# Every second unit of three attentions normalised on ScalarE instead of VectorE

## The chip, the cores and the metric

One core of one Trainium2 chip runs the whole program. The metric is the device time of one execution in microseconds (us); lower is better. The kernel before takes 2779.63 us, the median of three runs (2774.55 to 2781.0).

A core has TensorE (matrix products and transposes), VectorE, ScalarE, GpSimd, and SyncE, which issues most transfers. Each runs its own list of instructions in order; they meet at semaphores. In the profile they are PE (PEld for its weight loads), DVE, ACT, POOL and SP. SBUF is the on-chip memory, PSUM the banks that TensorE writes.

## The reference

Two transformer blocks on 512 tokens of width 1024. The first has a forgetting attention beside a linear recurrence and then a mixture of 16 experts; the second has a neighbourhood attention beside a grouped attention and then a mixture of 32 experts. All three attentions have 8 heads of width 64. What they share is this:

```
def gqa_attend(q, k, v):
    s = jnp.einsum('btkgd,bskd->bkgts', q, k)
    p = jax.nn.softmax(s.astype(jnp.float32), axis=-1).astype(q.dtype)
    return jnp.einsum('bkgts,bskd->btkgd', p, v)
```

The forgetting attention is causal (128, 256, 384 and 512 keys for the four blocks of 128 queries) and adds a difference of cumulated logarithms. The neighbourhood attention sees 256 context keys and two or three blocks of 128 near keys (512, 640, 640, 512 in all) and adds a table of biases. The grouped attention sees 768 keys in every block.

## The kernel before, in words

All three attentions call one function, `attend`. They are called "fa" (forgetting), "na" (neighbourhood) and "gq" (grouped). A **unit** is one head and one block of 128 queries, so there are 32 units in each attention, four to a head. `attend` writes the lists of TensorE, ScalarE and VectorE out by hand, in **steps** u = 0, 1, 2, ...; nothing reorders them afterwards. A unit passes through these operations:

- `score(u)` on TensorE (L978): logits into one of two PSUM areas, for even and odd units.
- `find_max(u)` on VectorE (L1076): the negated row maximum. In na the bias is added first (L1072).
- `exp(u)` on ScalarE (L1033): exponent and row sum in one pass, from PSUM into one of three SBUF tiles `probs` (two halves of `sb_rows`, and `sb_pair`). The sum is read out by a short second instruction.
- `invert(u)` on VectorE (L1083): the reciprocal of the row sum.
- `scale(u)` on VectorE (L1088): the unit's probabilities times that reciprocal, in place.
- `turn_probs(u)` on TensorE (L964): transposes of 128x128 blocks into a PSUM bank, up to four blocks to a bank. There are two such banks in turn; each transposed group waits till VectorE has read the group before the last (`split`).
- `rounded` on ScalarE (L1024) and `rest` on VectorE (L1065): the transposed probabilities as a rounded part and a remainder.
- `mix` on TensorE (L1003 to L1005): the product with the values, in two halves over two steps for each pair of units.

At step u TensorE does `score(u)`, `turn_probs(u-2)`, a half of `mix`; ScalarE does `rounded(u-2)`, `exp(u)`; VectorE does `find_max(u)`, `invert(u-1)`, `scale(u-1)`, `rest(u-2)`. Once in a head there are extras. The next head's queries are split in two parts: in fa and na by `q_hi` on ScalarE (L1192, L3071) and `q_lo` on VectorE (L1197, L3076); in gq by four more transposes, called the late group, with `rounded` and `rest` of their own. The finished head leaves PSUM through ScalarE (L1059, at a step that divides by four) and in na and gq also through VectorE (L1114, one step later). In fa and na some steps also split keys or values.

The three attentions are stages between barriers of all engines, so nothing of the stage behind one starts before its slowest engine is done.

Of the kernel before, what the change touches and what calls it, by code (L numbers as in the profile page):

```python
# [20 lines left out]
ALU = mybir.AluOpType  # L21
ACT = mybir.ActivationFunctionType
# [57 lines left out]
def sems(nc, ctx, prefix, *names):  # L80
    return namedtuple("Semaphores", names)(*[nc.alloc_semaphore(name=f"{prefix}_{n}") for n in names])
# [823 lines left out]
def attend(nc, k, name, spec, probs, turned, make, first=(), ahead=()):  # L905

    HEADS, TILES = NH, TT
    NU = HEADS * TILES
# [28 lines left out]

    logits = k.psum[:, 0:4, :].rearrange("p (b a) n -> p b (a n)", b=2)
    with stage(nc) as ctx:
        s = sems(nc, ctx, name, "scored", "biased", "max_ready", "exp_done", "inverted", "scaled", "turned", "rounded",  # L940
                 "split", "mixed", "out_hi", "out_lo")
        hooks = make(nc, ctx)
        neg_max, total, inverse = k.small[:, 0:2], k.small[:, 8:12], k.small[:, 16:20]
# [14 lines left out]
        @block.tensor  # L958
        def _(pe):
            def fill(m, srcs):  # L960
                if m >= 2:
                    pe.wait_ge(s.split, m - 1)
                for i, src in enumerate(srcs):
                    ins = pe.transpose(k.psum[:, 4 + m % 2, i * P:(i + 1) * P], src, k.ident[:])  # L964
                ins.then_inc(s.turned, 1)

            def score(u):
                h, t = u // TILES, u % TILES
                if t == 0:
                    hooks.queries_ready(pe, h)  # L970
                if u in needed:
                    pe.wait_ge(s.split, needed[u])
                if u == 0 and first:
                    pe.wait_ge(s.split, len(first))
                if u >= 2:
                    pe.wait_ge(s.exp_done, u - 1)
                for cols, lhs, rhs, start, stop in spec.products(h, t):
                    ins = pe.matmul(logits[:, u % 2, cols], lhs, rhs, start=start, stop=stop)  # L978
                ins.then_inc(s.scored, 1)

            def turn_probs(u):
                pe.wait_ge(s.scaled, u + 1)
                for i, (g0, g1) in enumerate(parts(u)):
                    fill(at["p", u, i], [probs[u % 3][:, g * P:(g + 1) * P] for g in range(g0, g1)])

            def mix(pair, half):
                h = pair // 2
                last = 2 * pair + 1
                if half == 0:
                    pe.wait_ge(s.split, at["p", last, len(parts(last)) - 1] + 1)  # L990
                    if pair == 0:
                        hooks.values_ready(pe)
                    if pair % 2 == 0 and h >= 2:
                        pe.wait_ge(s.out_hi, h - 1)
                        if spec.splits:
                            pe.wait_ge(s.out_lo, h - 1)
                entries = spec.mix(h, pair % 2)
                middle = (len(entries) + 1) // 2
                for n in (range(middle) if half == 0 else range(middle, len(entries))):
                    v_hi, v_lo, slot, e0, e1 = entries[n]  # L1000
                    dst = k.psum[:, 6 + h % 2, 256 * (pair % 2) + e0 * P:256 * (pair % 2) + e1 * P]
                    p_hi, p_lo = (x[:, pair % 2, slot, e0 * P:e1 * P] for x in (hi, lo))
                    pe.matmul(dst, v_hi, p_hi, start=n == 0, stop=False)  # L1003
                    pe.matmul(dst, v_hi, p_lo, start=False, stop=False)
                    ins = pe.matmul(dst, v_lo, p_hi, start=False, stop=n == len(entries) - 1)  # L1005
                ins.then_inc(s.mixed, 1)

            for m, group in enumerate(first):
                fill(m, group["src"])
            for u in range(STEPS):  # L1010
                if u < NU:
                    score(u)
                if 2 <= u <= NU + 1:
                    turn_probs(u - 2)
                if mixing(u) is not None:
                    mix(*mixing(u))
                for i, group in enumerate(spec.late.get(u, ())):
                    fill(at["l", u, i], group["src"])

        @block.scalar  # L1020
        def _(act):
            def rounded(m, dst, src):
                act.wait_ge(s.turned, m + 1)
                act.activation(dst, src, ACT.Copy).then_inc(s.rounded, 1)  # L1024

            def exp(u):
                act.wait_ge(s.max_ready, u + 1)
                if u >= 3:
                    act.wait_ge(s.turned, at["p", u - 3, len(parts(u - 3)) - 1] + 1)
                if u >= 4:  # L1030
                    act.wait_ge(s.inverted, u - 3)
                n = spec.n(u % TILES)
                act.activation(probs[u % 3][:, 0:n], logits[:, u % 2, 0:n], ACT.Exp, bias=neg_max[:, u % 2:u % 2 + 1],  # L1033
                               accum_out=total[:, u % 4:u % 4 + 1]).then_inc(s.exp_done, 1)

            hooks.act(act)
            for m, group in enumerate(first):
                rounded(m, group["hi"], bank(m, group["hi"].shape[-1]))
            for u in range(STEPS):
                if 2 <= u <= NU + 1:  # L1040
                    v = u - 2
                    if v >= 4 and v % 2 == 0:
                        act.wait_ge(s.mixed, v - 2)
                    for i, (g0, g1) in enumerate(parts(v)):
                        m = at["p", v, i]
                        dst = hi[:, (v // 2) % 2, g0:g1, (v % 2) * P:(v % 2 + 1) * P]
                        rounded(m, dst, bank(m, (g1 - g0) * P).rearrange("p (g n) -> p g n", n=P))
                if u < NU:
                    exp(u)
                for i, group in enumerate(spec.late.get(u, ())):  # L1050
                    if group["after"]:
                        act.wait_ge(s.scored, group["after"])
                    rounded(at["l", u, i], group["hi"], bank(at["l", u, i], group["hi"].shape[-1]))
                hooks.act_step(act, u, s)
                if leaving(u) is not None:
                    h = leaving(u)
                    act.wait_ge(s.mixed, 4 * h + 4)
                    dst, rows = spec.out(h)[0], spec.out(h)[2]
                    act.activation(dst, k.psum[rows, 6 + h % 2, :], ACT.Copy).then_inc(s.out_hi, 1)  # L1059

        @block.vector
        def _(dve):
# [16 lines left out]
            def invert(u):  # L1079
                dve.wait_ge(s.exp_done, u + 1)  # L1080
                if u >= 4:
                    dve.wait_ge(s.scaled, u - 3)
                dve.reciprocal(inverse[:, u % 4:u % 4 + 1], total[:, u % 4:u % 4 + 1]).then_inc(s.inverted, 1)  # L1083

            def scale(u):
                part = probs[u % 3][:, 0:spec.n(u % TILES)]
                dve.wait_ge(s.inverted, u + 1)
                dve.tensor_scalar(part, part, inverse[:, u % 4:u % 4 + 1], None, ALU.mult).then_inc(s.scaled, 1)  # L1088

            hooks.dve(dve)  # L1090
            for m, group in enumerate(first):
# [2 lines left out]
            for u in range(STEPS):  # L1094
                if u < NU:
                    find_max(u)
                if 1 <= u <= NU:
                    invert(u - 1)
                    scale(u - 1)
                if 2 <= u <= NU + 1:  # L1100
                    v = u - 2
                    for i, (g0, g1) in enumerate(parts(v)):
                        m = at["p", v, i]
                        dst, half = (x[:, (v // 2) % 2, g0:g1, (v % 2) * P:(v % 2 + 1) * P] for x in (lo, hi))
                        rest(m, dst, bank(m, (g1 - g0) * P).rearrange("p (g n) -> p g n", n=P), half)
                for i, group in enumerate(spec.late.get(u, ())):
                    m, rows = at["l", u, i], group["rows"]
                    rest(m, group["lo"], k.psum[rows, 4 + m % 2, 0:group["lo"].shape[-1]], group["hi"][rows])
                hooks.dve_step(dve, u, s)
                if spec.splits and leaving(u - 1) is not None:  # L1110
                    h = leaving(u - 1)
                    out_hi, out_lo, rows = spec.out(h)
                    dve.wait_ge(s.out_hi, h + 1)
                    dve.tensor_tensor(out_lo, k.psum[rows, 6 + h % 2, :], out_hi.bitcast(F32), ALU.subtract).then_inc(s.out_lo, 1)  # L1114
# [2360 lines left out]
```

## Time and profile before

The profiled execution took 2780.48 us, its span 2778.7 us.

| engine | busy us | share of the span |
|---|---|---|
| PE | 2509.2 | 90% |
| PEld | 2018.0 | 73% |
| DVE | 2171.2 | 78% |
| ACT | 1600.8 | 58% |
| POOL | 473.3 | 17% |

Most of this is the two mixtures of experts. The attentions are three short stretches: fa from about 248 to 324 us, na from 1064 to 1182, gq from 1183 to 1301. In a timeline a row has the start, the duration, the engine, the line and the operation, the tile written and those read, the shapes, the count of instructions merged, and in brackets how long the engine had been idle and what ended that. An instruction's duration can overlap the next one's start by a little, so what counts for the pace is the distance of two starts.

### The profile page before, as it was taken

The numbers are of one execution on the slowest core, as the hardware profiler recorded it, in microseconds if no ns is written. First come the engines' busy times: TensorE is split into PE (matmuls) and PEld (weight loads), VectorE is DVE, ScalarE is ACT, GpSimd is POOL, SyncE is SP. The second block draws the span as 40 slices with busy tenths as digits, with TensorE's granted clock in tenths as the row PEclk, the third lists the DMA queues.
The fourth block names the chain that finished last, engine by engine and source line by source line (L and its number), as shares of the span: only waits on it lengthen the run. The fifth ranks groups of instructions, "written<-read, shape, count | busy, mean of one in ns | idle before, by whom it ended". The sixth has DMA issues, their size and how long they took to land. (4 is left out here: it accounts for less than half of the span.)

```text
span 2778.7 us, 35256 instructions
## 1 busy us (share of the span) xinstructions
PE 2509.2 (90%) x11844; PEld 2018.0 (73%) x11844; DVE 2171.2 (78%) x2098; ACT 1600.8 (58%) x1495; POOL 473.3 (17%) x330
## 2 busy tenths in 40 slices
PE   7987786999979997878968999999999999999994
PEld 6843665777768885767755888788888878888883
DVE  6777765999963426877666999999999999999995
ACT  3224634777745324555215777777777777777773
POOL 1212001222200000000011222222222222222220
PEclk9998977999989998989967999999999999999997
DMA  9765216999963420020226999999999999999995
GB/s 328 255 210 187 58 46 216 352 366 381 381 245 97 142 77 1 1 92 31 101 101 219 351 365 362 374 369 365 363 362 360 356 360 358 371 374 367 364 361 176
DMA packets 252415, 711.54 MB, mean 256 GB/s; under 512 B 35002, under 2 KB 68041, under 8 KB 250095
## 3 DMA queue, kind: packets, MB, share of 16 engines
q1 hardware_dynamic: 226132, 640.27, 62.8%
q0 software_dynamic: 22240, 59.81, 7.8%
q10 hardware_dynamic: 3968, 10.49, 1.0%
q8 instruction: 44, 0.72, 0.1%
q14 instruction: 31, 0.25, 0.0%
HBM read 691.55 MB, written 41.49 MB: 264 GB/s over the span
## 5 line engine op out<-in xcount | busy, mean ns | idle before, releaser
L51 PE MATMUL psum_all<-sb_ring_r,sb_arena_r 128*128 128x512 f32 (+1 forms) x2352 | 909.1, 387 | 0.0
L159 DVE TENSOR_TENSOR sb_ring_r<-sb_ring,sb_hi_ring_r 128x2048 fp32r<-128x2048 f32 x285 | 644.3, 2285 | 140.7 <-ACT sb_hi_ring_r L150 134.4
L159 DVE TENSOR_TENSOR sb_ring_r<-sb_ring,sb_arena_r 128x2048 fp32r<-128x2048 f32 x258 | 582.4, 2285 | 51.4 <-ACT sb_arena_r L150 51.2
L150 ACT ACTIVATE sb_arena_r<-sb_ring 128x2048 fp32r<-128x2048 f32 x258 | 485.1, 1911 | 216.6 <-DMA sb_ring<-in_w_gu_dram 206.7
L150 ACT ACTIVATE sb_hi_ring_r<-sb_ring 128x2048 fp32r<-128x2048 f32 x285 | 540.8, 1914 | 83.1 <-DMA sb_ring<-in_w_gu_dram 33.9
L51 PEld LDWEIGHTS psum_all<-sb_ring_r,sb_arena_r 128*128 128x128 f32 x2352 | 448.2, 191 | 90.3
L50 PE MATMUL psum_all<-sb_hi_ring_r,sb_arena_r 128*128 128x512 f32 (+1 forms) x1304 | 498.0, 382 | 15.3 <-DVE sb_ring_r L159 5.2
L52 PE MATMUL psum_all<-sb_hi_ring_r,sb_arena_r 128*128 128x512 f32 (+1 forms) x1304 | 493.6, 379 | 0.0
L50 PE MATMUL psum_all<-sb_arena_r 128*128 128x512 f32 x1064 | 430.5, 405 | 7.2 <-DVE sb_arena_r L2324 2.5
L52 PE MATMUL psum_all<-sb_arena_r 128*128 128x512 f32 x1080 | 427.9, 396 | 0.0
L50 PEld LDWEIGHTS psum_all<-sb_hi_ring_r,sb_arena_r 128*128 128x128 f32 x1304 | 248.3, 190 | 70.5 <-issue 10.2
L52 PEld LDWEIGHTS psum_all<-sb_hi_ring_r,sb_arena_r 128*128 128x128 f32 x1304 | 248.1, 190 | 50.2
L50 PEld LDWEIGHTS psum_all<-sb_arena_r 128*128 128x128 f32 x1064 | 201.1, 189 | 67.4 <-DVE sb_ring_r L159 25.0
L52 PEld LDWEIGHTS psum_all<-sb_arena_r 128*128 128x128 f32 x1080 | 205.0, 190 | 47.8
L2093 POOL DMA_INDIRECT y_dram<-sb_arena x34 | 87.1, 2563 | 837.0 <-ACT sb_arena L2257 837.0
L50 PE MATMUL psum_all<-sb_arena_r,sb_hi_ring_r 128*128 128x512 f32 (+1 forms) x440 | 178.2, 405 | 23.8 <-DVE sb_hi_ring_r L787 10.4
L51 PE MATMUL psum_all<-sb_arena_r,sb_hi_ring_r 128*128 128x512 f32 (+1 forms) x440 | 176.7, 401 | 0.0
L2076 POOL COPY sb_arena<-sb_ids 128x1 int32 (+1 forms) x54 | 149.3, 2765 | 35.8 <-DMA y_dram<-sb_arena 22.9
L52 PE MATMUL psum_all<-sb_arena_r,sb_ring_r 128*128 128x512 f32 x384 | 152.5, 397 | 0.0
L50 PEld LDWEIGHTS psum_all<-sb_arena_r,sb_hi_ring_r 128*128 128x128 f32 (+1 forms) x440 | 84.1, 191 | 46.2 <-DVE sb_hi_ring_r L787 10.6
L2081 POOL DMA_INDIRECT sb_arena<-xn_dram,sb_arena x54 | 97.2, 1800 | 64.3 <-POOL sb_arena L2076 37.2
L2319 DVE TENSOR_TENSOR sb_arena_r<-psum_all,sb_arena_r 128x1024 fp32r<-128x1024 f32 x54 | 65.6, 1215 | 51.2 <-ACT sb_arena_r L2233 51.2
(475 smaller groups left out, 3241.9 us busy)
## 6 DMA issues: line engine op xcount, KB each, us to landing
sb_ring<-in_w_gu_dram SPq DMA_DIRECT2D x272, 1024.0 KB, 7.0
sb_ring<-in_w_dn_dram SPq DMA_DIRECT2D x136, 1024.0 KB, 9.4
sb_ring<-in_w_e_gate_dram SPq DMA_DIRECT2D x36, 1024.0 KB, 7.8
sb_ring<-in_w_e_up_dram SPq DMA_DIRECT2D x36, 1024.0 KB, 7.8
sb_ring<-in_w_e_down_dram SPq DMA_DIRECT2D x36, 1024.0 KB, 7.2
sb_ring<-in_w_in_dram SPq DMA_DIRECT2D x27, 1024.0 KB, 5.8
sb_arena<-in_w_ada_dram POOLq DMA_DIRECT2D x32, 512.0 KB, 5.6
sb_ring<-in_w_mod_dram SPq DMA_DIRECT2D x16, 1024.0 KB, 5.0
```

The costliest lines, as they stand in the source:

```text
L50: eng.matmul(out, a[0], b[0], start=start, stop=False)
L51: eng.matmul(out, a[0], b[1], start=False, stop=False)
L52: return eng.matmul(out, a[1], b[0], start=False, stop=stop)
L150: act.activation(s.hi[c % len(s.hi)], s.raw[c % len(s.raw)], ACT.Copy).then_inc(s.hi_made, 1)
L159: dve.tensor_tensor(s.lo[c % len(s.lo)], s.raw[c % len(s.raw)], s.hi[c % len(s.hi)].bitcast(F32), ALU.subtract).then_inc(s.lo_made, 1)
L2076: pool.tensor_copy(idx, R.ids[:, bass.ds(j, 1)]).then_inc(s.idx, 1)
L2081: pool.indirect_dma_start(xg, None, m.x, bass.IndirectOffsetOnAxis(ap=idx.bitcast(U32), axis=0), bounds_check=T - 1, oob_is_err=False).the ...
L2093: pool.indirect_dma_start(m.y, place, rows, None, compute_op=ALU.add).then_inc(s.y_stored, 16)
L2319: dve.tensor_tensor(part, banks, turned_banks(x_hi[p], KD)[0].bitcast(F32), ALU.subtract).then_inc(s.x_lo, 1)
```

## The change

`scale(u)` of every odd unit moves to ScalarE, as a copy with the reciprocal as a scale for each partition. It stands in ScalarE's list behind `exp(u+1)`, the exponent of the next unit. Even units stay with VectorE. The semaphore `scaled` becomes two, one for each engine, and the waits on it follow. In the two causal or near attentions the odd units are those with 256 and 512 keys (fa) and with 640 and 512 (na); in gq all have 768.

```
             def turn_probs(u):
-                pe.wait_ge(s.scaled, u + 1)
+                pe.wait_ge(s.scaled_act if u % 2 else s.scaled_dve, u // 2 + 1)
...
+            def scale(u):
+                part = probs[u % 3][:, 0:spec.n(u % TILES)]
+                act.wait_ge(s.inverted, u + 1)
+                act.activation(part, part, ACT.Copy, scale=inverse[:, u % 4:u % 4 + 1]).then_inc(s.scaled_act, 1)
+
             hooks.act(act)
...
                 if u < NU:
                     exp(u)
+                if 1 <= u <= NU and u % 2 == 0:
+                    scale(u - 1)
                 for i, group in enumerate(spec.late.get(u, ())):
...
                 if u >= 4:
-                    dve.wait_ge(s.scaled, u - 3)
+                    dve.wait_ge(s.scaled_act if u % 2 else s.scaled_dve, u // 2 - 1)
                 dve.reciprocal(inverse[:, u % 4:u % 4 + 1], total[:, u % 4:u % 4 + 1]).then_inc(s.inverted, 1)
...
-                dve.tensor_scalar(part, part, inverse[:, u % 4:u % 4 + 1], None, ALU.mult).then_inc(s.scaled, 1)
+                dve.tensor_scalar(part, part, inverse[:, u % 4:u % 4 + 1], None, ALU.mult).then_inc(s.scaled_dve, 1)
...
                     invert(u - 1)
-                    scale(u - 1)
+                    if u % 2:
+                        scale(u - 1)
```

ScalarE in the grouped attention, a head in the middle of it, before. L1033 is `exp`, L1024 `rounded`, L1059 the finished head; `sb_rows` and `sb_pair` hold probabilities.

```order
L1024 ACTIVATE sb_hi_ring_r<-psum_all 128x4x128
L1024 ACTIVATE sb_hi_ring_r<-psum_all 128x2x128
L1033 ACTIVATE sb_rows,sb_small<-psum_all,sb_small 128x768
L1024 ACTIVATE sb_hi_ring_r<-psum_all 128x4x128
L1024 ACTIVATE sb_hi_ring_r<-psum_all 128x2x128
L1033 ACTIVATE sb_pair,sb_small<-psum_all,sb_small 128x768
L1059 ACTIVATE sb_arena_r<-psum_all 64x512
```

The same place in the changed kernel, where L1039 is the new `scale` and L1066 the finished head:

```order
L1024 ACTIVATE sb_hi_ring_r<-psum_all 128x4x128
L1024 ACTIVATE sb_hi_ring_r<-psum_all 128x2x128
L1033 ACTIVATE sb_rows,sb_small<-psum_all,sb_small 128x768
L1024 ACTIVATE sb_hi_ring_r<-psum_all 128x4x128
L1024 ACTIVATE sb_hi_ring_r<-psum_all 128x2x128
L1033 ACTIVATE sb_pair,sb_small<-psum_all,sb_small 128x768
L1039 ACTIVATE sb_rows<-sb_rows,sb_small 128x768
L1066 ACTIVATE sb_arena_r<-psum_all 64x512
```

One instruction over the whole unit now stands between an even unit's exponent and what followed it, and the next `rounded` on ScalarE belongs to the unit that this instruction scales.

VectorE in the grouped attention before, two steps. L1076 is `find_max`, L1083 `invert`, L1088 `scale`, L1065 `rest`.

```order
L1076 TENSOR_REDUCE sb_small<-psum_all 128x1
L1083 RECIPROCAL sb_small<-sb_small 128x1
L1088 TENSOR_SCALAR sb_pair<-sb_pair,sb_small 128x768
L1065 TENSOR_TENSOR sb_hi_ring_r<-psum_all,sb_hi_ring_r 128x4x128
L1065 TENSOR_TENSOR sb_hi_ring_r<-psum_all,sb_hi_ring_r 128x2x128
L1076 TENSOR_REDUCE sb_small<-psum_all 128x1
L1083 RECIPROCAL sb_small<-sb_small 128x1
L1088 TENSOR_SCALAR sb_rows<-sb_rows,sb_small 128x768
L1065 TENSOR_TENSOR sb_hi_ring_r<-psum_all,sb_hi_ring_r 128x4x128
L1065 TENSOR_TENSOR sb_hi_ring_r<-psum_all,sb_hi_ring_r 128x2x128
```

And in the changed kernel, where the lines are L1083, L1090, L1095 and L1072:

```order
L1083 TENSOR_REDUCE sb_small<-psum_all 128x1
L1090 RECIPROCAL sb_small<-sb_small 128x1
L1095 TENSOR_SCALAR sb_pair<-sb_pair,sb_small 128x768
L1072 TENSOR_TENSOR sb_hi_ring_r<-psum_all,sb_hi_ring_r 128x4x128
L1072 TENSOR_TENSOR sb_hi_ring_r<-psum_all,sb_hi_ring_r 128x2x128
L1083 TENSOR_REDUCE sb_small<-psum_all 128x1
L1090 RECIPROCAL sb_small<-sb_small 128x1
L1072 TENSOR_TENSOR sb_hi_ring_r<-psum_all,sb_hi_ring_r 128x4x128
L1072 TENSOR_TENSOR sb_hi_ring_r<-psum_all,sb_hi_ring_r 128x2x128
```

Every second step of VectorE has lost its `scale`. The list of TensorE is the same, apart from which semaphore it waits for.

## Rows read from the trace of the kernel before

**Rows 1.** Busy time by stretch: fa, na, gq (us, engines, clock, DMA).
```profile
248.00:315.00 67.00, 52.40 (x340) 47.83 (x340) 55.97 (x130) 41.42 (x109) 16.04 (x4) 0.82 0.38 88
1064.00:1182.00 118.00, 88.12 (x624) 81.14 (x624) 98.10 (x199) 63.48 (x136) 1.84 (x2) 0.88 0.00 1
1183.00:1303.00 120.00, 95.55 (x652) 84.15 (x652) 95.91 (x182) 71.38 (x151) 0.00 (x0) 0.93 0.15 54
```

**Rows 2.** Waits in gq, 1183 to 1302 us: total, times, longest.
```profile
DVE sb_arena_r L1065 <- ACT sb_arena_r L1024: 12.8, 11, 2.1
...
ACT sb_rows L1033 <- DVE sb_small L1076: 7.8, 6, 3.5
```

**Rows 3.** Waits in na, 1064 to 1182 us.
```profile
ACT sb_rows L1033 <- DVE sb_small L1076: 20.0, 18, 2.6
```

**Rows 4.** Timeline of VectorE in gq, one head.
```profile
1251.40 0.94 DVE L1076 TENSOR_REDUCE sb_small<-psum_all 128x1 f32<-128x768 f32 x1
...
1260.57 1.02 DVE L1065 TENSOR_TENSOR sb_hi_ring_r<-psum_all,sb_hi_ring_r 128x512 fp32r<-128x512 f32 x2
1262.69 0.69 DVE L1065 TENSOR_TENSOR sb_arena_r<-psum_all,sb_arena_r 64x512 fp32r<-64x512 f32 x1 [1.11 <-ACT sb_arena_r L1024]
...
1264.03 0.96 DVE L1076 TENSOR_REDUCE sb_small<-psum_all 128x1 f32<-128x768 f32 x1
```

**Rows 5.** Timeline of ScalarE in gq, the same head.
```profile
1252.37 0.90 ACT L1033 ACTIVATE sb_rows<-psum_all,sb_small 128x768 f32<-128x768 f32 x1 [0.70 <-DVE sb_small L1076]
...
1257.06 0.87 ACT L1024 ACTIVATE sb_hi_ring_r<-psum_all 128x512 fp32r<-128x512 f32 x2 [0.83 <-PE psum_all L964]
1257.82 0.91 ACT L1033 ACTIVATE sb_pair<-psum_all,sb_small 128x768 f32<-128x768 f32 x1
...
1262.06 0.60 ACT L1024 ACTIVATE sb_arena_r<-psum_all 128x512 fp32r<-128x512 f32 x1 [0.77 <-PE psum_all L964]
```

**Rows 6.** Timeline of TensorE in gq, the same head.
```profile
1253.81 0.84 PE L964 MATMUL psum_all<-sb_ident,sb_pair 128*128 128x128 f32 x6 [0.80 <-DVE sb_hi_ring_r L1065]
...
1256.33 0.85 PE L964 MATMUL psum_all<-sb_ident,sb_rows 128*128 128x128 f32 x6
...
1261.31 0.66 PE L964 MATMUL psum_all<-sb_ident,sb_arena 128*128 128x128 f32 x4 [0.54 <-DVE sb_hi_ring_r L1065]
```

**Rows 7.** A copy on ScalarE from SBUF to SBUF, timeline in gq.
```profile
1191.33 0.83 ACT L3189 ACTIVATE sb_arena_r<-sb_arena 128x768 fp32r<-128x768 f32 x1
```

**Rows 8.** Timeline of ScalarE in fa, a little over one head.
```profile
302.92 0.58 ACT L1033 ACTIVATE sb_rows<-psum_all,sb_small 128x384 f32<-128x384 f32 x1 [1.06 <-DVE sb_small L1076]
...
303.87 0.38 ACT L1024 ACTIVATE sb_hi_ring_r<-psum_all 128x256 fp32r<-128x256 f32 x1 [0.29 <-PE psum_all L964]
304.32 0.69 ACT L1033 ACTIVATE sb_pair<-psum_all,sb_small 128x512 f32<-128x512 f32 x1
...
305.90 0.36 ACT L1033 ACTIVATE sb_rows<-psum_all,sb_small 128x128 f32<-128x128 f32 x1
...
306.25 0.58 ACT L1059 ACTIVATE sb_arena<-psum_all 64x512 f32<-64x512 f32 x1
306.86 0.60 ACT L1024 ACTIVATE sb_hi_ring_r<-psum_all 128x512 fp32r<-128x512 f32 x1
307.35 0.47 ACT L1033 ACTIVATE sb_rows<-psum_all,sb_small 128x256 f32<-128x256 f32 x1
...
309.91 0.58 ACT L1033 ACTIVATE sb_pair<-psum_all,sb_small 128x384 f32<-128x384 f32 x1 [1.05 <-DVE sb_small L1076]
```

**Rows 9.** Timeline of TensorE in fa: transposes of two units in a row.
```profile
303.40 0.44 PE L964 MATMUL psum_all<-sb_ident,sb_rows 128*128 128x128 f32 x2
...
304.87 0.55 PE L964 MATMUL psum_all<-sb_ident,sb_rows 128*128 128x128 f32 x3
```

**Rows 10.** The scaling line on VectorE, whole span (busy, mean ns | idle before).
```profile
L1088 DVE TENSOR_SCALAR sb_rows<-sb_rows,sb_small 128x768 f32<-128x768 f32 (+5 forms) x66 | 37.4, 567 | 2.3
```

**Rows 11.** Table loads of ScalarE at the exponent's line: ns, first and last start.
```profile
L1033 ACT ACT_TABLE_LOAD  x2: 1283/1283/1283, 249.8 to 1065.3; - x2
```

More of the change, by code:

```diff
@@ L939, in attend @@
     with stage(nc) as ctx:
-        s = sems(nc, ctx, name, "scored", "biased", "max_ready", "exp_done", "inverted", "scaled", "turned", "rounded",
+        s = sems(nc, ctx, name, "scored", "biased", "max_ready", "exp_done", "inverted", "scaled_dve", "scaled_act", "turned", "rounded",
                  "split", "mixed", "out_hi", "out_lo")
```

## The prediction

> **What bounds the kernel now.** I read three stretches alone, since the change touches nothing else: the busy time by stretch first, then the waits inside them, then the timelines of one head, engine by engine. In the stretches VectorE is busy 56.0 of 67 us (fa), 98.1 of 118 (na) and 95.9 of 120 (gq), and ScalarE only 41.4, 63.5 and 71.4 [rows 1]. Read as shares, that says that VectorE is the bound and ScalarE has room. But TensorE is at 52.4, 88.1 and 95.6, level with VectorE in gq. The timelines tell more. In gq the transposes of one unit follow those of the unit before by 2.52 us (1253.81 to 1256.33, [rows 6]), with the product of a half pair and the next score between them and no idle before the second, so TensorE has next to no slack of its own. A head takes 12.63 us (1251.40 to 1264.03, [rows 4]); in it VectorE waits once, 1.11 us, for the rounding of the late group (11 such waits in gq, 12.8 us, [rows 2]). So three engines run at nearly one pace, each in a fixed order. What matters is whether the new place of `scale` makes a chain through all three that is longer than that pace.
>
> **What goes from VectorE.** 48 of 96 scalings. At the mean of 0.567 us [rows 10] that is 27 us of busy time, some 22 to 25 on its queue, since starts lie a little closer than durations. It would be the gain if VectorE alone set the pace.
>
> **What comes to ScalarE.** 48 scalings. No row shows a copy with a scale for each partition. From one side: a plain SBUF copy of 768 columns takes 0.83 us [rows 7]. From the other: the exponent, which also reads an operand for each partition, takes 0.90 for 768, 0.69 for 512 and 0.47 for 256 columns [rows 5, 8]. I take the exponent's price, as the nearest in operands; the copy's would take about 0.07 us off each, and I allow 0.04 more for the SBUF source. Nothing is to be had below the copy, which does less. (The Trainium skill, "ScalarE: Activation LUTs", section "What ACT_TABLE_LOAD costs", charges about 93 ns for each operand that is a pointer for each partition and gives 280 ns + 0.833 ns a column with one. By that an estimate for 768 columns is 0.92 us, and the sum below would be under 1 us larger; the rows at 0.90 with such an operand and 0.83 without agree.)
>
> **Where it lies.** ScalarE's list at an even step is now `rounded(u-2)`, `exp(u)`, `scale(u-1)`, and its next work is `rounded(u-1)`, of the very unit that it has just scaled. Between the two TensorE must transpose. Before, VectorE scaled that unit while ScalarE was in `exp(u)`, so the transposes ran behind `exp(u)` and not behind `exp(u)` plus a scaling. Queued on ScalarE behind the scaling are the finished head, `rounded(u-1)` and `exp(u+1)`; queued on TensorE behind the waiting transposes are the next `mix` and `score(u+1)`, for which VectorE's `find_max(u+1)` waits. So I add the links by distances of starts.
>
> *gq, two steps with the late group.* From the start of an even exponent: the exponent 0.90; scaling 0.90 and a hand-over of 0.03 (1262.06 + 0.60 to 1262.69, [rows 4, 5]); transposes to rounding 0.73 (1256.33 to 1257.06, [rows 5, 6]); rounding to `rest` 0.63 (1262.06 to 1262.69); `rest` to the late transposes, which need its bank, 0.74 (1260.57 to 1261.31); these to their own `rest` 1.38 (1261.31 to 1262.69); that to the next maximum 1.34 (1262.69 to 1264.03); maximum to exponent 0.97 (1251.40 to 1252.37). The sum is 7.62 us. Before it is 1257.82 to 1264.03 + 0.97, or 7.18. **+0.44.**
>
> *gq, the other two steps.* Exponent 0.90, scaling and hand-over 0.93, then TensorE's own round until the next unit's transposes 2.52, then 0.73 to the rounding and 0.76 from there to the exponent (1257.06 to 1257.82, [rows 5]): 5.84 us. Before it is 12.63 - 7.18 = 5.45. **+0.39.** A head costs +0.83. The first head is spent filling up, so seven count: **+5.8 us**.
>
> *fa, from the 128-key to the 256-key exponent.* The exponent holds ScalarE 0.35 (305.90 to 306.25), scaling 512 columns 0.69 + 0.03, transposes to rounding 0.73, rounding to exponent 0.49 (306.86 to 307.35, [rows 8]): 2.29 us; before 1.45 (305.90 to 307.35). **+0.84**. In the three heads in which keys are split there, ScalarE was later before as well, and I take off a third of it there: +0.75 on the average.
>
> *fa, from the 384-key exponent to the next 128-key one.* 0.58, scaling 256 columns 0.47 + 0.03, TensorE's round 1.47 (303.40 to 304.87, [rows 9]), from those transposes to the exponent 1.03 (304.87 to 305.90): 3.58 us; before 2.98 (302.92 to 305.90, [rows 8]). **+0.60.** Between the two lies the splitting of the queries, which the change leaves alone. Together +1.35 on a head of 6.99 us (302.92 to 309.91), seven heads: **+9.5 us**.
>
> *na.* Here VectorE also adds a bias, and ScalarE waits for its maxima far longer (20.0 us, 18 times, [rows 3], against 7.8 us, 6 times, in gq, [rows 2]). So the added scaling lies partly in waits, and VectorE's lighter list is worth something. If all the saving came through it would be two scalings a head, about 0.9 us, or -7 us; if the chain bound as in gq, +0.83 a head, or +7. I take the middle, **0**, and keep both ends.
>
> *Ends of the stages.* The last unit is odd; its scaling of 0.62 or less becomes 0.90 or less, with nothing beside it: +0.3 three times, **+0.9**. TensorE's work, the transfers and the order of everything else stay as they are.
>
> The sum is 5.8 + 9.5 + 0 + 0.9 = **+16.2 us** on the profiled 2780.48, so 2796.7. That execution lies 0.85 above the median of 2779.63, so I forecast **2796 us**. What it would be if everything were the copy's price: two scalings on the chain in each of 14 heads, 0.07 each, 2 us less.
>
> **The rivals.**
>
> *Partly hidden, no change to speak of.* na gives its full -7, and half of the lengthening in fa and gq finds cover, because I read one head of each and the waits there may be slack: 16.2 / 2 - 7 is +1; at a little less cover +3. Speaking for it is ScalarE's idle time of 26 to 54 us in each stretch [rows 1]; against it that this idle time lies in front of roundings that wait for transposes, which come later now. **2782 us**.
>
> *VectorE sets the pace, the kernel is faster.* Then the place of the scaling is covered and half of line L1088 goes: -22 us, **2758 us**. It decides if ScalarE gets to its scaling and on to the next rounding within two of VectorE's steps without waiting for TensorE. For it: VectorE's busy share in na. Against it: the 2.52 us of TensorE without idle time, which this cannot shorten, so in gq it can't hold.
>
> *The clock falls too.* TensorE now waits once in every pair. The mean granted clock is 0.82, 0.88 and 0.93 of 2.4 GHz in the three stretches [rows 1], so the engine spends parts of each at 1.2 GHz. If na and gq fell to fa's 0.82, their matrix work would grow by 88.1 x (0.88/0.82 - 1) + 95.6 x (0.93/0.82 - 1) = 19 us, of which about half is on the path: 16 + 10, **2806 us**.
>
> *The copies force table loads.* Exponents and copies already alternate on ScalarE with only two loads of 1.283 us at this line [rows 11], and the new one is a copy too. If each new copy did force one, 48 x 2 x 1.283 is 123 us, 2920. (The Trainium skill, same page, section "Table sets: the hidden batching unit", has the copy in every set, so that none is needed; the two loads agree.)
>
> **How the numbers follow.** Forecast 0.63, its own range 2788 to 2802; partly hidden 0.15; VectorE's pace 0.10; the clock 0.11; tables 0.01. For eight in ten I leave out the faster case and the far end of the clock's: **2781 to 2808**. What a measurement of this kernel can tell from no change is about 0.2%, or 5.6 us. Faster by more has 0.10; within it is most of the partly hidden case, 0.13; slower has the rest, 0.77.
>
> **What would show it.** The new line at about 0.90 us for 768 columns, and no new table load. A head of gq at about 13.5 us between maxima instead of 12.63, one of fa at about 8.3 instead of 7.0; na about as long as it was. VectorE's busy time down by some 25 us and its idle time up by more. On TensorE idle time before L964 that ends with ScalarE's new line. I am wrong if the chain is covered: then the transposes of odd units start without idle time, the heads are no longer than before, and na is visibly shorter.

## The result

The changed kernel is slower. Its median is 2802.28 us (2796.70 to 2804.49, 4 runs) against 2777.86 us (2774.55 to 2781.00, 4 runs) on the same chip: a ratio of 1.0085 with a 95% interval of 1.0065 to 1.0105, or +24 us. A second comparison gave 2799.30 against 2775.49, 1.0084 (1.0070 to 1.0097). The forecast was 2796 in a range of 2781 to 2808, from a lengthening of 16.2 us.

The busy time of the whole span of the changed kernel, from its page, in us, share and instructions:

```profile
PE 2510.8 (90%) x11844; PEld 2019.3 (72%) x11844; DVE 2151.0 (77%) x2050; ACT 1631.8 (58%) x1543; POOL 479.5 (17%) x330
```

VectorE has lost 20 us of work and ScalarE has gained 31, and with shares of 77% and 58% neither looks like the bound of a kernel that lost 24. The three attentions themselves, each from its first instruction to the first of what follows it, and the time that each whole kernel measured, are these (us, the last column from the medians beside before's on the same chip):

| kernel | fa | na | gq | sum against before | measured against before |
|---|---|---|---|---|---|
| before | 76.3 | 119.2 | 118.7 | | |
| changed | 86.2 | 126.4 | 122.5 | +20.8 | +24.4 |
| changed, second run | 85.7 | 126.3 | 122.5 | +20.2 | +23.8 |

What is left between the last two columns, 3 to 4 us, lies within the interval of the measurement (1.0070 is +19.4 us). The trace of before itself lay at 2780.48, above its median: between fa and na it took 739 us, and 735 and 736 in the two traces of the changed kernel. That is why the two profiled executions differ by 16.2 us only, and it is no success of the forecast's sum.

**gq.** ScalarE in a late head of gq in the changed kernel; L1033 is the exponent, L1039 the moved scaling, L1024 the rounding:

```profile
1258.33 0.91 ACT L1033 ACTIVATE sb_rows<-psum_all,sb_small 128x768 f32<-128x768 f32 x1
1259.12 0.21 ACT L1033 ACTIVATION_READ_ACCUMULATOR sb_rows<-psum_all,sb_small 128x1 f32 x1
1259.21 0.94 ACT L1039 ACTIVATE sb_rows<-sb_rows,sb_small 128x768 f32<-128x768 f32 x1
...
1260.89 0.88 ACT L1024 ACTIVATE sb_hi_ring_r<-psum_all 128x512 fp32r<-128x512 f32 x2 [0.28 <-PE psum_all L964]
...
1265.96 0.90 ACT L1033 ACTIVATE sb_rows<-psum_all,sb_small 128x768 f32<-128x768 f32 x1 [0.70 <-DVE sb_small L1083]
```

TensorE meanwhile, in the same head:

```profile
1256.87 0.82 PE L964 MATMUL psum_all<-sb_ident,sb_pair 128*128 128x128 f32 x6
...
1260.20 0.88 PE L964 MATMUL psum_all<-sb_ident,sb_rows 128*128 128x128 f32 x6 [0.76 <-ACT sb_rows L1039]
```

The two even exponents are 7.63 us apart (1258.33 to 1265.96), where the forecast had summed 7.62. The transposes of the odd unit, which came 2.52 us after the ones before [rows 6], come after 3.33, and the idle time is now ended by L1039. And VectorE, the same place:

```profile
1251.55 0.96 DVE L1083 TENSOR_REDUCE sb_small<-psum_all 128x1 f32<-128x768 f32 x1
...
1257.07 0.96 DVE L1083 TENSOR_REDUCE sb_small<-psum_all 128x1 f32<-128x768 f32 x1 [0.32 <-PE psum_all L978]
...
1261.52 1.02 DVE L1072 TENSOR_TENSOR sb_hi_ring_r<-psum_all,sb_hi_ring_r 128x512 fp32r<-128x512 f32 x2 [0.36 <-ACT sb_hi_ring_r L1024]
...
1264.99 0.94 DVE L1083 TENSOR_REDUCE sb_small<-psum_all 128x1 f32<-128x768 f32 x1
```

A head takes 13.44 us (1251.55 to 1264.99), 12.63 before [rows 4]. VectorE, which had one wait in a head, now also waits for scores and roundings: it has less to do and is later.

**fa.** ScalarE in fa, a little over one head:

```profile
307.68 0.58 ACT L1033 ACTIVATE sb_rows<-psum_all,sb_small 128x384 f32<-128x384 f32 x1 [1.06 <-DVE sb_small L1083]
...
308.25 0.50 ACT L1039 ACTIVATE sb_rows<-sb_rows,sb_small 128x256 f32<-128x256 f32 x1
309.27 0.39 ACT L1024 ACTIVATE sb_hi_ring_r<-psum_all 128x256 fp32r<-128x256 f32 x1 [0.53 <-PE psum_all L964]
...
311.27 0.36 ACT L1033 ACTIVATE sb_rows<-psum_all,sb_small 128x128 f32<-128x128 f32 x1
...
311.62 0.72 ACT L1039 ACTIVATE sb_pair<-sb_pair,sb_small 128x512 f32<-128x512 f32 x1
312.23 0.58 ACT L1066 ACTIVATE sb_arena<-psum_all 64x512 f32<-64x512 f32 x1
313.08 0.60 ACT L1024 ACTIVATE sb_hi_ring_r<-psum_all 128x512 fp32r<-128x512 f32 x1 [0.27 <-PE psum_all L964]
313.57 0.47 ACT L1033 ACTIVATE sb_rows<-psum_all,sb_small 128x256 f32<-128x256 f32 x1
...
316.13 0.58 ACT L1033 ACTIVATE sb_pair<-psum_all,sb_small 128x384 f32<-128x384 f32 x1 [1.04 <-DVE sb_small L1083]
```

From the 384-key exponent to the 128-key one 3.59 us (summed 3.58, before 2.98), from there to the 256-key one 2.30 (summed 2.29, before 1.45, [rows 8]), the third stretch 2.56 as before. The stage's end is another matter. These are ScalarE's rows of the last finished head, with the time that it waited for TensorE's last products, before the change and in the changed kernel:

```profile
323.48 0.59 ACT L1059 ACTIVATE sb_arena<-psum_all 64x512 f32<-64x512 f32 x1 [2.43 <-PE psum_all L1005]
332.92 0.59 ACT L1066 ACTIVATE sb_arena<-psum_all 64x512 f32<-64x512 f32 x1 [3.64 <-PE psum_all L1005]
```

The same twelve products start at 321.82 and at 330.06, so they take 1.66 us before and 2.86 in the changed kernel: most of them are at the low level of TensorE's clock there.

**na.** Here the forecast had left the sum at zero. Two heads by stretch in the changed kernel, from one 640-key maximum to its like a head later (us, busy time and instructions of each engine, granted clock, DMA):

```profile
1112.93:1126.72 13.79, 11.05 (x81) 10.57 (x80) 10.58 (x23) 8.23 (x18) 0.00 (x0) 0.88 0.00 0
1126.72:1140.55 13.83, 11.09 (x81) 10.61 (x80) 10.52 (x22) 8.26 (x18) 0.00 (x0) 0.88 0.01 1
```

And the same view of before, for four heads in a row:

```profile
1107.53:1119.82 12.29, 9.85 (x81) 8.99 (x80) 11.35 (x25) 7.02 (x16) 0.00 (x0) 1.00 0.00 0
1119.82:1132.87 13.05, 11.29 (x81) 10.61 (x80) 11.38 (x24) 7.03 (x16) 0.00 (x0) 0.87 0.01 1
1132.87:1145.96 13.09, 11.31 (x81) 10.50 (x80) 11.46 (x25) 7.02 (x16) 0.00 (x0) 0.87 0.01 2
1145.96:1158.29 12.33, 9.88 (x81) 9.04 (x80) 11.28 (x24) 7.03 (x16) 0.00 (x0) 1.00 0.00 0
```

Before, these heads came in two kinds: 12.3 us with TensorE at 2.4 GHz throughout, and 13.1 us at a mean of 0.87 of it. In the changed kernel every head from the fourth on is at 0.88, and each is 13.8. TensorE there:

```profile
1129.83 0.77 PE L964 MATMUL psum_all<-sb_ident,sb_rows 128*128 128x128 f32 x5 [2.74 <-ACT sb_rows L1039]
...
1131.07 1.45 PE L978 MATMUL psum_all<-sb_ring_r,sb_arena_r 128*128 128x256 f32 x6
1132.32 1.27 PE L964 MATMUL psum_all<-sb_ident,sb_pair 128*128 128x128 f32 x5
```

It stands still for 2.74 us until the 640-key unit is scaled, and shortly after, the same six score products take 1.45 us that take 0.86 to 0.92 elsewhere, and five transposes 1.27 instead of 0.77: the level of 1.2 GHz. Before, the same wait was 1.76 us in the heads of either kind, and in those of 13.1 us the low level came behind it too:

```profile
1121.96 1.05 PE L964 MATMUL psum_all<-sb_ident,sb_rows 128*128 128x128 f32 x5 [1.76 <-DVE sb_rows L1088]
...
1123.99 1.59 PE L978 MATMUL psum_all<-sb_ring_r,sb_arena_r 128*128 128x256 f32 x6
```

So there were two questions for the chip: is it the place of the scaling, or its load, that costs; and how much of na is the clock.

### The profile page after: what moved, and what is told of

It is laid out like the page before. It is cut to its first block and busy times, and to the rows that moved or that the text cites. A ratio compares the mean times of both kernels' runs of the same rounds, so it can differ in the third digit from the quotient of the medians.

```text
span 2795.0 us, 35256 instructions
## 1 busy us (share of the span) xinstructions
PE 2510.8 (90%) x11844; PEld 2019.3 (72%) x11844; DVE 2151.0 (77%) x2050; ACT 1631.8 (58%) x1543; POOL 479.5 (17%) x330
## 5 line engine op out<-in xcount | busy, mean ns | idle before, releaser
L50 PEld LDWEIGHTS psum_all<-sb_arena_r,sb_hi_ring_r 128*128 128x128 f32 (+1 forms) x440 | 83.7, 190 | 46.5 <-DVE sb_hi_ring_r L787 10.6
```

Source lines behind the costliest of these rows:

```text
L50: eng.matmul(out, a[0], b[0], start=start, stop=False)
```

## The experiments

Theory: the odd unit's transposes now stand behind an exponent and a scaling on ScalarE, and the rounding, the scores and the next maxima behind those transposes (the chain). Rivals: ScalarE's added load costs wherever it stands; the hand-over between ScalarE and TensorE costs whatever the size; VectorE sets the pace.

**One attention at a time.** A switch by the stage's name, three kernels:

```
+    moved = name in ('fa',)        # and ('na',), ('gq',)
...
-                if 1 <= u <= NU and u % 2 == 0:
+                if moved and 1 <= u <= NU and u % 2 == 0:
                     scale(u - 1)
```

> The change in the forgetting attention (fa) alone. Chain theory (each odd unit's transposes now stand behind an exponent and a scaling on ScalarE): fa longer by 9.5 us between its start and the start of what follows, as in the changed kernel's trace, the other two attentions as before; the whole about +9 us. Rival, something outside the attentions makes a part of the changed kernel's loss (its trace has only 20 us of the measured 24 inside them): the whole differs from the stage's own lengthening by 3 us or more.

Measured: 2788.98 us, ratio 1.0045 (1.0031 to 1.0058), +12 us; fa 85.5 us (+9.2), na and gq as before. The 3 us between stage and whole are again inside the interval; they are also just what the rival named, so this run does not rule it out.

> The change in the neighbourhood attention (na) alone. Chain theory: na longer by about 7 us, with every full head near 13.8 us at a granted clock of 0.87 of full, where before some heads took 12.3 at 1.0 and others 13.1 at 0.87. Rival, the long heads in the changed kernel came from fa's lengthening before them (another state of the clock at na's start): the heads stay at 12.3 to 13.1 and na is no longer than before.

Measured: 2783.42 us, ratio 1.0026 (1.0015 to 1.0037), some +7 us. The later heads are at 13.8 us as expected. The three before them took 16.5, 15.8 and 15.2, where the changed kernel has 16.5, 14.4 and 13.8, so that na took 129.8 us (+10.6) in the profiled execution. That one took 2791.2 us, as one other of the seven did; the other five took 2781 to 2784, so na was probably shorter in those, which no trace shows. The heads of 13.8 come without fa's lengthening: the rival falls.

> The change in the grouped attention (gq) alone. Chain theory: late heads at 13.43 us instead of 12.63, the stage and the whole about +4 us. The forecast's own term was +5.8 us for the stage plus 0.3 at its end. If the three single changes add up to the whole change, they sum to +20 to +24 us; if they interact, they don't.

Measured: 2781.72 us, ratio 1.0014 (1.0005 to 1.0023), +4 us; gq 122.8 us (+4.1). The three together are +23 us, the whole change +24: within their intervals they add up.

**The same work in another place.** ScalarE scales ahead of the exponent, and VectorE inverts ahead of the maximum:

```
+                if moved and 1 <= u <= NU and u % 2 == 0:
+                    scale(u - 1)
                 if u < NU:
                     exp(u)
-                if moved and 1 <= u <= NU and u % 2 == 0:
-                    scale(u - 1)
...
+                if moved and 1 <= u <= NU and u % 2 == 0:
+                    invert(u - 1)
                 if u < NU:
                     find_max(u)
```

> The change in all three attentions, but ScalarE scales an odd unit ahead of the next unit's exponent instead of behind it, and VectorE inverts that unit's sum ahead of the next maximum. Both engines do the same work as in the changed kernel. Chain theory: the transposes run beside the exponent again; in gq ScalarE's round is 0.76 + 0.84 + 0.90 + 0.76 + 0.90 plus a wait, 4.9 us for two units, under TensorE's 5.05, so gq and fa are about as before and na may gain up to 0.9 us a head; the whole -8 to +3 us against before. Rival, the load on ScalarE itself is the cost, wherever it stands: still +16 to +24 us.

Measured: 2777.47 us, ratio 1.0000 (0.9991 to 1.0009). All of the loss is gone with the same instructions on the same engines, so the rival of the load falls for na and gq. By stage: fa 79.0 (+2.7), na 115.6 (-3.7), gq 115.3 (-3.4), together -4.4, where the whole shows 0.0 with an interval of about 2.5 us to each side.

**Only where it pays.** The same, for na and gq alone (`moved = name in ('na', 'gq')`).

> ScalarE scales odd units ahead of the next exponent, as in the run before, but in na and gq only; fa stays as it was before the change. In the trace of that run na and gq were 3.7 and 3.4 us shorter than before and fa 2.7 us longer. Chain theory: these add up, the whole is 5 to 8 us under before, heads of na at 11.8 us at full clock and of gq near 12.2. Rival, those differences were the clock's chance in one execution: within 2 us of before.

Measured: 2771.51 us against 2777.81, ratio 0.9979 (0.9970 to 0.9988): 6 us faster than before, and faster than both kernels. na 116.0 (-3.2) and gq 115.3 us (-3.4). ScalarE in gq of this kernel, where L1037 is the exponent, L1043 the scaling, L1028 the rounding:

```profile
1247.97 0.87 ACT L1028 ACTIVATE sb_hi_ring_r<-psum_all 128x512 fp32r<-128x512 f32 x2 [0.82 <-PE psum_all L965]
1248.73 0.94 ACT L1043 ACTIVATE sb_rows<-sb_rows,sb_small 128x768 f32<-128x768 f32 x1
1249.56 0.90 ACT L1037 ACTIVATE sb_pair<-psum_all,sb_small 128x768 f32<-128x768 f32 x1
...
1251.19 0.87 ACT L1028 ACTIVATE sb_hi_ring_r<-psum_all 128x512 fp32r<-128x512 f32 x2
```

And TensorE there:

```profile
1247.24 0.84 PE L965 MATMUL psum_all<-sb_ident,sb_rows 128*128 128x128 f32 x6
...
1249.72 0.87 PE L965 MATMUL psum_all<-sb_ident,sb_rows 128*128 128x128 f32 x6
```

The transposes of the scaled unit run beside the exponent, 2.48 us after the ones before and with no idle time, and the rounding finds them done.

**The load at the place, with nobody waiting.** VectorE scales all units as before; ScalarE makes an idle copy of the same form:

```
+                if 1 <= u <= NU and u % 2 == 0:
+                    n = spec.n((u - 1) % TILES)
+                    spare = k.neg_sel.rearrange("p h n -> p (h n)")[:, 256:256 + n]
+                    act.wait_ge(s.spared, u // 2 - 1)
+                    act.activation(spare, k.x[:, 0, 0:n], ACT.Copy, scale=k.ones[:, 0:1]).then_inc(s.spared, 1)
```

> VectorE scales every unit as before the change; ScalarE makes in addition, at the place of the changed kernel's scaling, a copy of the same size and form between two tiles that nobody reads. So it has the load and the place, and nobody waits for it. Chain theory: gq and na lose at most 1 to 2 us each, since ScalarE's round fits beside it; fa loses 0.6 us a head where ScalarE had no idle time before (exponent of 128, finished head, rounding), some 4 us; the whole +4 to +7. Rival, ScalarE's load alone is the cost: +16 to +24.

Measured: 2784.09 us, ratio 1.0029 (1.0019 to 1.0039), +6 us by the medians and +8 by the ratio; fa 79.9 (+3.6), na 120.5 (+1.2), gq 120.8 (+2.1). In fa (L1063 the idle copy, L1073 the finished head) the load does cost, since ScalarE has no idle time there:

```profile
309.03 0.36 ACT L1037 ACTIVATE sb_rows<-psum_all,sb_small 128x128 f32<-128x128 f32 x1
...
309.37 0.72 ACT L1063 ACTIVATE sb_neg_sel<-sb_x,sb_ones 128x512 f32<-128x512 f32 x1
309.99 0.58 ACT L1073 ACTIVATE sb_arena<-psum_all 64x512 f32<-64x512 f32 x1
310.46 0.58 ACT L1028 ACTIVATE sb_hi_ring_r<-psum_all 128x512 fp32r<-128x512 f32 x1
310.94 0.47 ACT L1037 ACTIVATE sb_rows<-psum_all,sb_small 128x256 f32<-128x256 f32 x1
```

1.91 us from exponent to exponent, against 1.45 before and 2.30 in the changed kernel. So of fa's 9.9 us some 3.6 are load, and of the 20 us in all about a third. This run keeps VectorE's scalings, which the change takes off, so it should overstate the load rather than understate it; no run shows that by itself.

**VectorE's lighter list alone.** `scale` returns for odd units after raising its semaphore:

```
+                if u % 2:
+                    dve.sem_inc(s.scaled_dve, 1)
+                    return
```

> Odd units are not scaled at all, on neither engine: that part of the computation is left out. It shows what VectorE's lighter list is worth with nothing given back. Chain theory: TensorE's round of 2.52 us a unit in gq and the handing over between engines hold most of it; -6 to -14 us in all, with gq's pairs without late group still 5.05 or more. Rival, VectorE sets the pace: -20 to -24 us.

The whole time (2841.01 us) says nothing: the unscaled units change which experts the tokens go to, and the second mixture loads 288 chunks of its first weights instead of 272:

```profile
sb_ring<-in_w_gu_dram SPq DMA_DIRECT2D x288, 1024.0 KB, 6.8
```

The stages are ahead of that and can be read: fa 75.3 (-1.0), na 116.3 (-3.0), gq 115.6 (-3.1), -7 us in all. VectorE's odd scalings were worth no more than that, at full relief and with nothing given back. The scaling ahead of the exponent gets all of it in na and gq, and 0.3 to 0.7 us more in each. That kernel also inverts earlier, and no run moves the inversion alone, so a part of its gain can be the inversion's.

**A shorter link.** The changed kernel with a scaling of 128 columns:

```
-                part = probs[u % 3][:, 0:spec.n(u % TILES)]
+                part = probs[u % 3][:, 0:P]
                 act.wait_ge(s.inverted, u + 1)
```

> The changed kernel, but ScalarE's scaling covers 128 columns of the odd units only; the rest stays unscaled, that part of the computation is left out. Place and waits are the changed kernel's, the link is shorter: about 0.39 us instead of 0.92, 0.81, 0.73 and 0.50. Chain theory: a gq head 13.43 - 2 x 0.54 = 12.4 us, an na head shorter by 0.42 + 0.34 = 0.8, an fa head by 0.34 + 0.11 = 0.45; seven heads each give 16 us back of about 23, so +5 to +9 us against before. Rival, what costs is the hand-over between ScalarE and TensorE in itself, whatever the size: +16 to +24 still.

Again the experts change (280 chunks) and only stages count: fa 82.8 (+6.5), na 119.8 (+0.6), gq 115.6 (-3.1), +4 us in all, where the changed kernel has +21. VectorE's maxima in gq, one head apart:

```profile
1252.83 0.94 DVE L1087 TENSOR_REDUCE sb_small<-psum_all 128x1 f32<-128x768 f32 x1
...
1265.28 0.96 DVE L1087 TENSOR_REDUCE sb_small<-psum_all 128x1 f32<-128x768 f32 x1
```

12.45 us, where 12.4 was expected; in fa the heads fell from 8.44 and 8.6 to 8.01 and 8.2. The link counts at full length, and the hand-over in itself is not the cost.

**The clock in na.** The changed kernel with TensorE given transposes that nobody reads ahead of its wait for odd units:

```
             def turn_probs(u):
+                if name == "na" and u % 2:          # second run: u % 4 == 1
+                    m = at["p", u, 0]
+                    if m >= 2:
+                        pe.wait_ge(s.split, m - 1)
+                    for _ in range(14):
+                        pe.transpose(k.psum[:, 4 + m % 2, 0:P], k.ident[:], k.ident[:])
```

> The changed kernel, but in na TensorE makes 14 transposes of the identity, which nobody reads, into the bank that it is about to fill, ahead of its wait for each odd unit's scaling. They take about 1.9 us at full clock, in a wait of 2.7 us for the 640-key units and a shorter one for the 512-key units. If the granted clock of 0.87 in the heads of 13.8 us comes from the engine's standing still in that wait, the heads return towards 13.1 us at a clock near 1.0, and na is 3 to 6 us shorter than the changed kernel's 126.4. Rival, the clock has nothing to do with it or the added transposes are in the way: heads at 13.8 or longer.

Measured: 2799.92 us, ratio 1.0093 (1.0076 to 1.0110). The clock is at 1.00, but a head still takes 13.45 us, 0.35 less than in the changed kernel, and na 126.0. The clock theory's size missed because the added work was longer than the wait for the 512-key unit: the step between a head's two 640-key maxima grew from 4.34 to 5.35 us, and with the added work only ahead of the 640-key units (the next run) it is 4.34 again. One head (as above):

```profile
1129.74:1143.21 13.47, 12.40 (x109) 11.99 (x108) 10.58 (x22) 8.14 (x18) 0.00 (x0) 1.00 0.01 1
```

> As the run with transposes of the identity in na, but only ahead of the wait for the 640-key odd units, where TensorE stood still for 2.7 us; the 512-key ones, where the added work was longer than the wait (a maximum 5.37 us after the one before instead of 4.36), have none. Clock theory: at a granted clock of 1.0 and with that second delay gone, a head of na takes 13.45 - 1.0 = 12.45 us, where the changed kernel takes 13.8 at 0.88; na is 119 to 121 us long instead of 126.4, the whole 5 to 7 us under the changed kernel. Rival, the lengthening of na is the chain's own and only a little of it the clock: heads at 13.1 or more.

Measured: 2793.86 us, 5.4 under the changed kernel beside it; na 120.5 us, 5.9 under. Two heads:

```profile
1125.70:1138.16 12.46, 11.21 (x95) 10.56 (x94) 10.49 (x23) 8.26 (x18) 0.00 (x0) 1.00 0.00 1
1138.16:1150.58 12.42, 11.16 (x94) 10.51 (x94) 10.56 (x24) 8.28 (x18) 0.00 (x0) 1.00 0.00 0
```

12.45 us as expected. Of the 1.5 us that a head of na at full clock gained, 1.35 are the clock and 0.15 is the chain. The heads that were at 0.87 before gained 0.7 at nearly the same mean clock (0.88); by an estimate from these heads 0.8 of their 13.1 us was the clock's already (13.1 - 12.3), so 0.55 of their 0.7 is clock (1.35 - 0.8). The idle transposes were not tried in the kernel before.

**Which half of the other place does it.** Scaling ahead of the exponent in na and gq, but the inversion left behind the maximum:

```
+                if moved and 1 <= u <= NU and u % 2 == 0:
+                    scale(u - 1)
                 if u < NU:
                     exp(u)
```

> As the run with scaling first in na and gq alone, but VectorE keeps its old order, the maximum ahead of the inversion. ScalarE's scaling then waits for the next unit's maximum, which the exponent behind it waits for as well, so both the exponent and all behind it start some 0.9 us later in even steps. Chain theory: the gain of na and gq (7 us) is lost in large part: +-3 us of before. Rival, only the place on ScalarE counts and the inversion's place does not: the gain stays, -5 to -8 us.

Measured: 2780.69 us, ratio 1.0013 (1.0003 to 1.0023), +3 us; na 122.6 (+3.3), gq 117.5 (-1.2). Moving the scaling is not enough without the inversion; the inversion alone was not run. In na the loss is again mostly the clock. Two heads in a row of this kernel:

```profile
1130.41:1143.54 13.13, 11.09 (x80) 10.60 (x79) 10.50 (x22) 8.35 (x19) 0.00 (x0) 0.87 0.00 0
1143.54:1155.36 11.82, 9.70 (x80) 9.04 (x79) 10.51 (x23) 8.09 (x19) 0.00 (x0) 1.00 0.01 2
```

At full clock a head is as short as with both moves (11.72 to 11.86 us, all at 1.00), but four of five are at 0.87. TensorE waits 2.0 us there ahead of the 640-key unit's transposes, and 0.7 us with both moves.

**The change again.**

> The changed kernel once more, on the same chip as the run beside it. Its profiled execution lay 16 us above that of before and its timed ones 24. The single changes measured +12.1, +7.1 and +3.9 us by their ratios, together 23: if they add up, this one is +20 to +25 us over before, and fa, na and gq are again near 86, 126 and 122 us.

Measured as in the table above; fa, na and gq within 0.5 us of the first trace.

## Why the prediction was right, and where it was not

The time lies in the stated range of 2781 to 2808, and 0.3 us beyond the forecast's own 2788 to 2802. The mechanism, a chain through ScalarE's queue, was right; the total is near by some luck, as the terms show.

*What bounds the kernel.* Right: three engines at nearly one pace. Leaving VectorE's odd scalings out altogether gives 7 us of the 22 to 25 that left its queue. (Its scalings fell from 53.9 to 29.4 us of busy time in the changed kernel, as forecast.) That also disposes of the rival in which VectorE sets the pace.

*The price on ScalarE.* 0.90 us taken for 768 columns, 0.93 to 0.94 measured; 0.50 and 0.72 for 256 and 512, where 0.47 and 0.69 were taken. The 0.04 that was allowed above it for the SBUF source, but left out of the sum, was measured; no run shows that the source is the reason. (By the Trainium skill, "ScalarE: Activation LUTs", section "What ACT_TABLE_LOAD costs", the estimate was 0.92; the trace agrees within 0.02.) No table load was added: two at the exponent's line, as before [rows 11].

*gq.* The two sums, 7.62 and 5.84 us, came out at 7.63 and 5.79 (1252.54 to 1258.33). The stage grew by 3.8 us, not by 6.1. The step that was off is the count of heads: I let seven pay +0.83. Between the 768-column maxima of like place the seven heads' steps before were 13.16, 14.52, 13.66, 12.77, 12.63, 12.76 and 10.95 us, after 13.42, 14.50, 14.01, 13.44, 13.42, 13.45 and 11.74. Only four paid 0.67 to 0.79. The first, while the lists fill at a low granted clock (0.61 before, to 1202 us), paid 0.26; the next two, in which keys are turned as well, nothing and 0.35.

*fa.* The sums 3.58 and 2.29 came out at 3.59 and 2.30. That the stage came out at +9.9 against 9.8 with its end is luck. Between the 384-key maxima the seven heads grew by 7.7 us and not 9.5, since the first grew by 0.2 only, and the stretch behind the last of these maxima by 2.0 and not 0.3: 0.8 of that is the chain and 1.2 the last products at the low clock (with the change in fa alone that stretch grew by 1.45). And I called it all chain. The idle copy shows that 3.6 us is load on ScalarE, which the sum of starts contained without my naming it. It matters for what to do: the other place does not help fa (+2.7).

*na.* This is the step that failed: 0 taken, +7.1 measured, at the very end of the range of -7 to +7. The reasoning that the chain lies partly in waits was sound, a head at full clock is only 0.15 longer. What I priced under a rival, TensorE's clock, belonged here: 1.35 us for each head that had been at full clock, and less for the others (13.1 to 13.8). Under that rival I let na and gq both fall to 0.82 for 10 us. na fell from 0.88 over the stage to 0.85 and gq stayed above 0.9; the price was about 6 us in na, and 1.2 us more at fa's end.

*The sum.* 16.2 forecast, 20 to 21 by the stages, 24 by the runs. The misses of the stages have opposite signs, +7 in na and -2 in gq. What lifts the stages above the sum is the clock's part, which the forecast's own sum left out.

What stays open: whether the remaining 3 to 4 us between stages and whole are anything. All six kernels that scale on ScalarE in fa put the whole 2.4 to 4.6 us above the stages' sum by their medians; those that do not in fa put it within 1 us of it, and na alone 4 us below, where the profiled execution was a long one. The two traces of the changed kernel show nothing longer outside the three stages.

## What to carry to other kernels

Before moving work from the busiest engine to one that looks idle, write down who waits for its result and what stands ahead of it in the new queue, and add the distances of starts once round the loop through all engines. That sum was right to 0.05 us for a steady head in four places out of four, while busy shares pointed the other way. What missed was the count of heads, the stage's end and the stage that got no sum. Where the moved instruction stands decides more than which engine runs it: two places, identical work, 2802 us and 2777. And where a new wait falls on TensorE, price the products behind it at both levels of its clock.

## What was not expected of the hardware

TensorE's clock turned a wait into a longer one. In na it stood still for 1.8 us before and 2.7 us after ahead of the same transposes, and both are followed by products at 1.2 GHz; three of the last five full heads of before escaped that, and none of the same five in the changed kernel. Giving it 1.7 us of meaningless transposes in that gap returned 5.9 us over the stage. And leaving a scaling out of a softmax lengthened the kernel by 63 us, through the experts that the wrong values chose: where a kernel routes on its data, an experiment that changes values can be read by its stages only.
